# A two-branch attention layer in f32: two extra identity products in front of each score product of the prompt's dilated and stick-breaking stages

## What was changed

In front of the two score products of each unit (dilated) and of each wave (stick-breaking) stand two products of the 128 x 128 identity with itself, in f32, one into each of the two banks that the scores then overwrite (`start=True`). They come after the wait for the banks. That makes 96 products in the dilated stage and 48 in the stick-breaking stage.

```diff
@@ -791,6 +791,9 @@
                 if n >= 2:
                     pe.wait_ge(s_done, 2 * n - 2)
                 for h in range(2):
+                    bank = (n % 2 * 2 + h) * 512
+                    pe.matmul(sbank[:, bank:bank + P], K["ident"][:, :], K["ident"][:, :], start=True, stop=True)
+                for h in range(2):
                     part, bank = slice(h * HD, h * HD + HD), (n % 2 * 2 + h) * 512
                     last = pe.matmul(sbank[:, bank:bank + len(keys) * P], qk[part, g, t, hp, :],
@@ -1162,6 +1165,9 @@
                     if i >= 2:
                         pe.wait_ge(z_done, 2 * (i - 1))
+                    for h in range(2):
+                        bank = (i % 2 * 2 + h) * 512
+                        pe.matmul(zbank[:, bank:bank + P], K["ident"][:, :], K["ident"][:, :], start=True, stop=True)
                     for h in range(2):
                         part, bank = slice(h * HD, h * HD + HD), (i % 2 * 2 + h) * 512
                         last = pe.matmul(zbank[:, bank:bank + c.stop - c.start], qk[part, qt, hp, :],
```

## What the kernel has to compute

```python
def dilated_block(q, q_idx, k, v, window, dilation):      # windows 128, 512, 2048; dilations 1, 4, 16
    ...
    s = jnp.einsum('bqhd,bqjhd->bhqj', q, kg).astype(jnp.float32) * (HEAD_DIM ** -0.5)
    s = jnp.where(valid[None, None], s, -jnp.inf)
    lse = jax.nn.logsumexp(s, axis=-1)
    p = jnp.exp(s - lse[..., None])
    o = jnp.einsum('bhqj,bqjhd->bqhd', p.astype(v.dtype), vg)
    return o, lse.transpose(0, 2, 1)

def stick_breaking_block(q, q_pos, k, v, k_pos, sb_bias):
    z = jnp.einsum('bqhd,blhd->bhql', q, k).astype(jnp.float32) * (HEAD_DIM ** -0.5)
    z = z + sb_bias.astype(jnp.float32)[None, :, None, None]
    mask = (k_pos[None, :] < q_pos[:, None])[None, None]
    log_1m = jnp.where(mask, jax.nn.log_sigmoid(-z), 0.0)
    suffix = lax.cumsum(log_1m, axis=3, reverse=True) - log_1m
    a = jnp.where(mask, jnp.exp(jax.nn.log_sigmoid(z) + suffix), 0.0)
    o = jnp.einsum('bhql,blhd->bqhd', a.astype(v.dtype), v)
    ...
```

## Baseline

| | before |
|---|---|
| median of three runs | 2011.43 us |
| lowest run | 2007.81 us |
| profiled execution, its own time | 2004.48 us |
| its span in the profile | 2002.7 us |
| mean granted clock of PE | 0.972 of 2.4 GHz |
| PE busy | 1871.3 us (93%) |
| PE weight loads busy | 1600.9 us (80%) |
| DVE busy | 996.6 us (50%) |
| ACT busy | 587.3 us (29%) |

### Profiler output for the unedited kernel

The page is one execution under the profiler, slowest core; times in us unless marked ns, Lnnn a source line. Parts: engine busy times, 40 slices in busy tenths (PEclk is TensorE's granted clock), DMA queues, the critical chain, the costliest instruction groups (busy, mean ns, idle before and its releaser), DMA issues. The chain is left out here.

```text
span 2002.7 us, 30787 instructions
## 1 busy us (share of the span) xinstructions
PE 1871.3 (93%) x11662; PEld 1600.9 (80%) x11662; DVE 996.6 (50%) x1989; ACT 587.3 (29%) x982; POOL 116.9 (6%) x209
## 2 busy tenths in 40 slices
PE   7999999999777888899968999999999999999996
PEld 5777778999545455666658889999999999999995
DVE  5202442000374696665657274556546555555647
ACT  4211001111673585333322043122122122212213
POOL 0000000000100301333100001000000000000000
PEclk9999999999887799999979999999999999999998
DMA  6444446511612917999947115021112102102102
GB/s 222 171 171 171 171 176 261 222 45 46 187 28 85 329 58 285 374 384 392 347 143 253 55 45 171 22 63 43 41 41 63 34 29 63 42 21 63 42 16 109
DMA packets 138581, 274.40 MB, mean 137 GB/s; under 512 B 23641, under 2 KB 76522, under 8 KB 135978
## 3 DMA queue, kind: packets, MB, share of 16 engines
q1 hardware_dynamic: 116586, 154.59, 23.2%
q0 software_dynamic: 21888, 118.38, 16.2%
HBM read 243.24 MB, written 78.97 MB: 161 GB/s over the span
## 5 line engine op out<-in xcount | busy, mean ns | idle before, releaser
L2151 DVE TENSOR_TENSOR tl_x<-tl_x,tl_ps 128x512 f32<-128x512 f32 (+1 forms) x198 | 135.2, 687 | 187.0 <-PE tl_ps L2374 184.0
L499 PE MATMUL tl_ps<-tl_T_lo,tl_up_hi 128*128 128x364 f32 (+1 forms) x1008 | 222.3, 329 | 0.0
L499 PE MATMUL tl_ps<-tl_T_hi,tl_up_lo 128*128 128x364 f32 (+1 forms) x1008 | 222.3, 329 | 0.0
L499 PE MATMUL tl_ps<-tl_T_hi,tl_up_hi 128*128 128x364 f32 (+1 forms) x1008 | 222.2, 329 | 0.0
L499 PEld LDWEIGHTS tl_ps<-tl_T_hi,tl_up_hi 128*128 128x128 f32 x1008 | 175.0, 188 | 0.9
L499 PEld LDWEIGHTS tl_ps<-tl_T_hi,tl_up_lo 128*128 128x128 f32 x1008 | 174.8, 188 | 0.0
L499 PEld LDWEIGHTS tl_ps<-tl_T_lo,tl_up_hi 128*128 128x128 f32 x1008 | 174.8, 188 | 0.0
L469 PE MATMUL fr_ps<-fr_w_hi,h_hi 128*128 128x512 f32 x384 | 154.1, 401 | 2.7 <-DVE h_lo L365 2.7
L469 PE MATMUL fr_ps<-fr_w_hi,h_lo 128*128 128x512 f32 x384 | 152.8, 398 | 0.0
L469 PE MATMUL fr_ps<-fr_w_lo,h_hi 128*128 128x512 f32 x384 | 152.8, 398 | 0.0
L2374 PE MATMUL tl_ps<-tl_dn_hi,tl_f_hi 128*128 128x512 f32 x360 | 141.0, 392 | 0.0
(11 more groups left out here) (316 smaller groups left out, 3422.6 us busy)
## 6 DMA issues: line engine op xcount, KB each, us to landing
out_s<-in_cache POOLq DMA_DIRECT2D x8, 4080.0 KB, 20.7
all_lead<-in_w_up SPq DMA_DIRECT2D x44, 512.0 KB, 4.7
fr_raw<-in_w_in POOLq DMA_DIRECT2D x9, 2048.0 KB, 8.9
pg_pages<-in_pool POOLq DMA_DIRECT2D x64, 256.0 KB, 6.4
pg_pages<-in_pool SPq DMA_DIRECT2D x64, 256.0 KB, 7.3
pg_odds<-in_pool SPq DMA_DIRECT2D x64, 256.0 KB, 7.4
zs<-fr_zt SPq DMA_DIRECT2D x48, 256.0 KB, 2.0
tl_dn_raw<-in_w_down SPq DMA_DIRECT2D x22, 512.0 KB, 4.6
```

The lines of the kernel that those rows point to most:

```text
L499: last = pe.matmul(out[:, n * 512:n * 512 + b - a], lhs, rhs[:, a:b], start=(i == 0), stop=(i == len(pairs) - 1))
L2151: dve.tensor_tensor(x, x, banks[m % len(banks)][0:n, :], ALU.add).then_inc(added, 1)
```

## Measured

The edit cost 1.1% of the run time.

The changed kernel takes 2028.41 us (median of four, 2027.19 to 2032.84), the kernel before 2009.62 us (median of four on the same chips). The ratio is 1.0111 with a 95% interval of 1.0094 to 1.0128, about 22 us slower. One of the four runs before stands far apart, at 10188 us; without it their median is 2007.81 us. By the difference of medians the loss is 19 to 21 us, so 19 to 22 us is what the times give.

What follows compares the result with a forecast made beforehand. No single engine was taken to set the pace: PE late in the dilated stage, DVE in long stick-breaking pairs. 30 us of cost less 15 to 20 of clock credit left about +10 us: 2018 us, range 1998 to 2042.

Steps and rivals of the forecast that it cites:

- credit: Around 640 to 650 and 670 to 680 us: denser PE holds the high clock, giving back 15 to 20 us.
- The cost of a pair: Both stages: two identity products take 0.71 us at 2.4 GHz, 51 us in all for 48 units and 24 waves.
- How much of it lies on the path: Both stages: of 51 us added PE work, 30 us lengthen the run; the rest falls into idle PE or behind DVE.
- the late term: Dilated stage, last 20 or so units: PE has no gaps, so the pairs pay in full, 14 us.
- the other two: First 28 dilated units: half of 20 us counted, 10 us; stick-breaking stage: 6 us of 17, long waves behind full DVE.
- The other way that was named: Both stages: fill holds 2.4 GHz, mostly in idle PE; 30 us won against 15 paid, 1996 us; no separate chance.

## Afterwards

### Why the prediction was wrong

The forecast was a small loss, +10 us: 51 us of added PE work, 30 of them on the path, less about 20 given back by a steadier high clock. Measured were +22 us by the ratio (1.0111, interval 1.0094 to 1.0128), 19 to 21 us by the medians. The side and the range of 1998 to 2042 us held; the size was about half of the measured one. Two slips made it smaller still. The prediction's own credit of 15 to 20 us leaves 10 to 15 of the 30, and it took the low end; and 2018 us is 10 us above the lowest run before, 2007.81 us, but only 6.6 us above the median of 2011.43 us beside it.

**The main cause.** The added products stand in PE's own order, in front of products that it has to do anyway, and half or more of their 46 us of PE time is exposed. Late in the dilated stage, where PE has no gaps, the whole of a pair is paid: the period of a unit goes from 1.60 to 2.24 us, by the 0.64 us of the pair. Earlier in it, where PE waits for ACT's copy of the turned rows, the pair stands behind that wait. With the same products of the dilated stage moved ahead of the wait the kernel took 2020.8 us against 2028.4 us (ratio to before 1.0062 against 1.0111, 8 to 10 us less), and the first 38 units took 60.7 us against 67.2 us at the same clock of 0.98, in the fastest of its executions. With the dilated products alone the loss was 12 us, with the stick-breaking ones alone 4 us.

**The cost of a pair** (0.71 us read, 0.64 us from start to start) was 10% too high; 72 pairs are 46 us and not 51.

**How much of it lies on the path.** The prediction counted 10 us for 28 early dilated units, 14 for 20 late ones and 6 for the stick-breaking stage, 30 in all. Late were only 10 units: 38 are scored before the first transpose, after which PE has no gap, and 10 x 0.64 = 6.4 us would have been the term. The measured growths are net of what the clock gave or took. As an estimate, take as lost clock time of a stretch its length times one minus the granted clock, and add the change of it to the growth. The first 38 units grew by 10.2 us and lost 5 us less to the clock (57.0 x 0.11 = 6.3 before, 67.2 x 0.02 = 1.3 after): up to 15 us of cost. The last 10 grew by 8.7 and lost 3 more (16.4 x 0.13 = 2.1, 25.1 x 0.20 = 5.0): 6 us. The stick-breaking stage grew by 3.8 and lost 8 less (125.2 x 0.18 = 22.5, 129.0 x 0.11 = 14.2): up to 12 us. These are upper bounds where PE has gaps, and they add to 33 us. So the sum of 30 us was about right, but by luck: the late term was twice too large, and the other two were too small.

**The step that failed** is the credit: "A denser PE should hold the high clock over more of them; I count 20 us less a share hidden behind DVE, 15 to 20 us." By the same estimate the dilated stage lost 11.8 us to the clock before and 11.7 us after: the 5 us won in the first 38 units were lost again behind them, in the last 10 units and in the rest of the stage (42.1 x 0.08 before, 44.3 x 0.12 after). Only the stick-breaking stage won, 8 us. One pair of profiles is a rough measure. Over all profiles with and without 128-column products in a whole stage, the dilated stage lost 11.8 and 16.8 us without and 11.7 and 10.6 with them in the place of the change, and the stick-breaking stage 18.3 us without and 11.4 with them on average. That is a credit of 8 to 10 us where 15 to 20 were counted; with the forecast's 30 us of cost that makes 20 to 22 us, near the measured 19 to 22.

The rows show why the credit could not be had. The slow stretches of the changed kernel follow gaps of PE that no identity product stands in. These are the windows of the changed kernel (stretch, its length, busy of PE, PE weight loads, DVE, ACT and POOL with counts, granted clock, DMA share, GB/s) around PE's wait for the first scaled probabilities, and around the barrier between the two stages:

```profile
575.00:580.00 5.00, 5.00 (x36) 3.49 (x36) 3.62 (x24) 4.16 (x19) 0.00 (x0) 1.00 0.28 13
580.00:585.00 5.00, 1.77 (x12) 1.25 (x11) 3.72 (x21) 2.24 (x9) 0.00 (x0) 0.93 0.12 2
585.00:590.00 5.00, 5.00 (x24) 3.67 (x24) 2.09 (x12) 2.77 (x11) 0.00 (x0) 0.50 0.01 3
590.00:595.00 5.00, 5.00 (x27) 3.32 (x26) 1.68 (x10) 1.79 (x6) 0.00 (x0) 0.55 0.00 0
595.00:600.00 5.00, 5.00 (x49) 3.68 (x49) 2.88 (x20) 2.83 (x11) 0.00 (x0) 1.00 0.00 0
655.00:660.00 5.00, 0.75 (x4) 0.72 (x4) 0.94 (x3) 0.79 (x1) 0.00 (x0) 0.60 0.26 105
660.00:665.00 5.00, 4.18 (x18) 3.21 (x16) 2.16 (x3) 1.33 (x3) 0.00 (x0) 0.50 1.03 238
665.00:670.00 5.00, 4.31 (x19) 3.42 (x20) 1.75 (x6) 2.51 (x11) 0.00 (x0) 0.50 0.97 323
```

PE is busy 1.77 of 5 us between 580 and 585 us, and the clock is 0.50 to 0.55 in the next 10 us; it is busy 0.75 of 5 us at the barrier, and the clock stays at 0.50 for most of the next 20. The kernel before has the same two gaps: PE is busy 0.45 of 5 us between 570 and 575 us, with a clock of 0.62 in the next 5 us, and the stretch of 640 to 650 us at 0.50, one of the two on which the prediction built, lies behind the same barrier:

```profile
570.00:575.00 5.00, 0.45 (x2) 0.29 (x2) 3.71 (x20) 1.43 (x7) 0.00 (x0) 0.69 0.12 2
575.00:580.00 5.00, 5.00 (x32) 2.90 (x30) 3.12 (x18) 3.27 (x13) 0.00 (x0) 0.62 0.00 0
```

The added products stand behind each of the two waits in PE's order and so don't fill them. What is more, the products queued behind such a gap run at the low clock themselves: the pair at 588.45 us took 1.22 us and not 0.71. The Trainium skill, page "TensorE: Matmul & The Clock Gate", section "HAM oscillation — how this bites in real kernels", describes a matmul kernel whose waits let the clock drop, so that the work after each wait starts slow; the trace agrees at both gaps. That the gaps are the cause is read from the order of the rows; no run here closed one.

**The other way that was named** (30 us won against 15 paid, 1996 us) was far off, but its premise is not empty: with one column in place of 128 in each added product the granted clock stood at 0.50 for 125 us, from the first to the last score of the dilated stage, and the kernel took 2070.3 us, ratio 1.0311. With 128 columns it was 0.98 over the first 38 units; the kernel before had 0.89 there already from its own work.

### What to carry to other kernels

A filler for the clock of TensorE is paid at its full length wherever TensorE has no gap, so its place decides: put it where the engine would wait anyway and ahead of that wait, here worth 8 to 10 us of about 20. Before crediting a clock gain, list the slow stretches one by one and ask what gap stands ahead of each and whether the filler would lie in it. Count the units of each part from the trace, too: the part taken for 20 of 48 units was 10.

### What the runs showed of the hardware that was not expected

Less work made the kernel 42 us slower than the changed one: with one moving column in place of 128 in each of the 144 added products, TensorE was busy 33.0 of 33.0 and 40.0 of 40.0 us of the dilated stage, its weight loads 26.5 and 31.9 us, and the granted clock was 0.50 in both of these stretches of the dilated stage, where it was 0.98 with 128 columns. The Trainium skill, page "TensorE: Matmul & The Clock Gate", section "Part 1: The HAM clock gate", ties the clock to how busy the array has been of late. The busy time of the profile doesn't stand for that: here it was full and the clock stayed at 1.2 GHz, and the measurement decides. Why the clock stayed low in the dilated stage and not in the stick-breaking stage, where it was 0.83 with the same one-column products, stays open.

In the stick-breaking stage the lengths without any added product in it were 125.2, 122.5, 120.1 and 120.1 us at a clock of 0.82, 0.84, 0.87 and 0.87 in four profiles, and with 128-column products 129.0, 126.4 and 123.2 us at 0.89, 0.90 and 0.94. The means, 122.0 and 126.2 us, differ by 4.2 us; with products in this stage alone the timed runs lost 4.4 us. The 24 pairs are 15 us of work. How much of the other 11 us is hidden beside DVE and how much is the clock was not separated.
